# Side modulation halves moved from behind the odd levels' products to behind the values

**Trace summary.** One profiled execution on the slowest core, in us unless ns is written; L12 is line 12 of the kernel. 1 busy time (PEld: TensorE's weight loads), 2 busy tenths in 40 slices (PEclk: granted clock), 3 DMA queues, 4 the chain that ended last, 5 costly groups with the idle time before them and its releaser, 6 DMA issues. The chain is left out here.

```text
span 3472.0 us, 42690 instructions
## 1 busy us (share of the span) xinstructions
PE 2930.9 (84%) x16142; PEld 2249.8 (65%) x16142; DVE 2321.0 (67%) x3725; ACT 1053.6 (30%) x1579; POOL 969.8 (28%) x1028
## 2 busy tenths in 40 slices
PE   8899679948599879898699516777999999999999
PEld 6687368446386328685486202222998898987897
DVE  4657966687777666758866986565555655557654
ACT  3544210011100214542200101111544554546653
POOL 0000154465545660000354667776000000000000
PEclk9999689979799999998699758999999999999999
DMA  7755999999999984747999999999454454553253
GB/s 291 282 218 202 422 391 422 416 411 421 376 418 411 400 357 170 289 166 314 396 416 414 416 399 418 420 402 371 159 186 165 158 181 158 184 177 115 92 185 124
DMA packets 224554, 1034.20 MB, mean 298 GB/s; under 512 B 28816, under 2 KB 31376, under 8 KB 166288
## 3 DMA queue, kind: packets, MB, share of 16 engines
q0 software_dynamic: 147456, 536.94, 38.4%
q1 hardware_dynamic: 76944, 495.19, 38.0%
HBM read 1030.98 MB, written 1.05 MB: 297 GB/s over the span
## 5 line engine op out<-in xcount | busy, mean ns | idle before, releaser
L350 DVE TENSOR_TENSOR w_lo<-raw,w_hi 128x1024 fp32r<-128x1024 f32 (+1 forms) x460 | 551.2, 1205 | 492.6 <-ACT w_hi L337 491.7
L2145 POOL DMA_INDIRECT arena_layer<-in_peer_u,arena_layer x512 | 482.3, 942 | 1184.1 <-DVE arena_layer L2055 731.7
L2211 DVE CUSTOM_DVE_ANT_0 arena_layer<-arena_layer,ps 128x1024 f32<-128x1024 f32 x512 | 604.9, 1218 | 155.6 <-DMA arena_layer<-in_peer_u,arena_layer 125.0
L337 ACT ACTIVATE w_hi<-raw 128x1024 fp32r<-128x1024 f32 (+1 forms) x460 | 478.8, 1044 | 640.9 <-PE ps L738 637.9
L738 PE MATMUL ps<-hT_hi,w_hi 128*128 128x256 f32 x2240 | 636.3, 284 | 16.0 <-DVE hT_lo L943 6.0
L738 PE MATMUL ps<-hT_lo,w_hi 128*128 128x256 f32 x2240 | 634.8, 283 | 0.0
L738 PE MATMUL ps<-hT_hi,w_lo 128*128 128x256 f32 x2240 | 634.7, 283 | 0.0
L2207 DVE SCALAR_TENSOR_TENSOR ps<-arena_layer,ps 128x1024 f32<-128x1024 f32 x336 | 433.1, 1289 | 230.2 <-DMA arena_layer<-in_peer_v,arena_layer 218.4
L2145 POOL DMA_INDIRECT arena_layer<-in_peer_v,arena_layer x512 | 487.2, 952 | 263.9 <-DVE ps L2207 158.8
L738 PEld LDWEIGHTS ps<-hT_hi,w_hi 128*128 128x128 f32 x2240 | 430.9, 192 | 19.5 <-issue 19.5
L2245 PE MATMUL ps<-arena_layer,parts_context 128*128 128x512 f32 x704 | 346.8, 618 | 104.4 <-DMA arena_layer<-in_peer_v,arena_layer 96.6
(11 more groups left out here) (392 smaller groups left out, 3208.4 us busy)
## 6 DMA issues: line engine op xcount, KB each, us to landing
raw<-in_ffn_w_gu SPq DMA_DIRECT2D x122, 1024.0 KB
raw<-in_ffn_w_down SPq DMA_DIRECT2D x54, 1024.0 KB
raw<-in_w_ada SPq DMA_DIRECT2D x48, 1024.0 KB
raw<-in_w_in SPq DMA_DIRECT2D x44, 1024.0 KB
raw<-in_w_mod SPq DMA_DIRECT2D x40, 1024.0 KB
w_whole<-in_w_mod SPq DMA_DIRECT2D x32, 1024.0 KB
w_whole<-in_ffn_w_gu SPq DMA_DIRECT2D x32, 1024.0 KB
raw<-in_conv_w_in SPq DMA_DIRECT2D x18, 1024.0 KB
```

Of the source, the lines that this page charges most:

```text
L337: act.activation(self.hi[:, k, 0:g.chunks(t)[k] * g.cols], self.part(g, t, slot, k // 2, g.starts(t, k), g.starts(t, k + 1)), ACT.Copy).th ...
L350: dve.tensor_tensor(self.lo[:, k, 0:n], self.part(g, t, slot, k // 2, g.starts(t, k), g.starts(t, k + 1)), self.hi[:, k, 0:n].bitcast(F32) ...
L2145: gp.indirect_dma_start(self.grow[:, slot % GR, :], None, self.tables[slot // half_way], bass.IndirectOffsetOnAxis(ap=self.index[:, k:k + ...
L2211: dve.tensor_tensor_reduce(row, row, self.tile, 1.0, 0.0, ALU.mult, ALU.add, cell).then_inc(row_used.sem, 1)
```

**Timings so far.**

| what | value |
|---|---|
| median of three runs | 3469.16 us (3468.8 to 3475.76) |
| the profiled execution's own time | 3473.82 us |
| span of its profile | 3472.0 us |
| PE busy | 2930.9 us, 84% |
| DVE busy | 2321.0 us, 67% |
| ACT busy | 1053.6 us, 30% |
| side modulation products of the mixers, L833 (both layers) | 45.8 us busy, 4.0 us idle before them |

**Reference program.**

```python
mod = cond @ w_ada[l] + b_ada[l]                 # side modulation: a row times a large matrix
# HGRN2, per chunk and head
scores = jnp.einsum('bhtd,bhsd,bhtsd->bhts', q_, k_, decay)
intra = jnp.einsum('bhts,bhse->bhte', scores, v_)
# stick-breaking attention, per head
z = jnp.einsum('bhtd,bhsd->bhts', qh[:, :, t0:t1], kh[:, :, :t1]) * scale
log_1mb = jnp.where(causal, jax.nn.log_sigmoid(-z), 0.0)
after = lax.cumsum(log_1mb, axis=3, reverse=True) - log_1mb
w = jnp.where(causal, jnp.exp(jax.nn.log_sigmoid(z) + after), 0.0)
outs.append(jnp.einsum('bhts,bhsd->bhtd', w, vh[:, :, :t1]))
```

**Patch.** Of the halves behind the products of levels 1, 3 and 5, those that there were (three in layer 0, two in layer 1) go behind the values at n = 2, 4 and 6, one for each. The number of halves, and all other instructions, stay as they are.

```diff
-    BESIDE_VALUES = ((2, 3, 3, 3), (2, 3, 3, 3))
-    BESIDE_LEVELS = ((2, 1, 2, 1, 2, 1, 2, 2), (2, 1, 1, 1, 1, 0, 1, 2))
+    BESIDE_VALUES = ((2, 4, 4, 4), (2, 4, 4, 3))
+    BESIDE_LEVELS = ((2, 0, 2, 0, 2, 0, 2, 2), (2, 0, 1, 0, 1, 0, 1, 2))
```

**Effect.** The kernel needs nearly the same time, 0.16% more.

| | median | runs |
|---|---|---|
| before | 3475.70 us (3468.80 to 3481.78) | 31 |
| after | 3480.42 us (3473.63 to 3490.91) | 31 |
| ratio | 1.0016, 95% interval 1.0010 to 1.0023 | |

The changed kernel is slower by 0.16%, 4.7 us between the medians. With 31 runs in place of three the median of the kernel before is itself 6.5 us above the 3469.16 us that the prediction started from.

A forecast was written before the change was run, and what follows sets the result against it. It took the mixers to be bound by work passed between TensorE, ScalarE and VectorE, with layer 0 later paced by transfers. Gains of 1.4 us (layer 1) and 0.1 us (layer 0) took 3469.16 to 3467.7 us, range 3463.5 to 3472.5 us.

The forecast's parts named there:

- What bounds the stage: Seven levels of each layer's mixers: TensorE, ScalarE and VectorE hand work round; the chain gains about 1.0 us.
- Layer 0: the transfers' pace: Layer 0 mixers: 22 transfers, 2.56 us each, set even products and sums from about 157 us; gain 0.1 us.
- Layer 1: 0.5 to 0.9 us at each of two places, 1.4 us: Layer 1 mixers: scores start 1.0 us earlier, even products only about 0.5 us earlier; 1.4 us gained together.
- The slower way: All five places: fourth half delays even products by 1.06 us, later weight traffic adds as much; about 3479 us, slower 0.06.
- The range: Whole kernel: 3463.5 to 3472.5 us around 3467.7 us; chance 0.87 of a change within 0.2%.

The follow-up runs named there:

- its partner: Kernel before with each side-half transfer in the mixers cut to a quarter of its bytes, old order: 3471.07 us against 3474.48 us, ratio 0.9990.
- the second trace: Trace of the changed kernel timed once more with no edit, against the kernel before: 3481.98 us against 3473.16 us, ratio 1.0021.

**Why the prediction was wrong.**

The measured cause: in layer 0 the weight transfers set the pace, and each transfer can start only when one of four slots has been used. A half that moves from ahead of the scores to behind the values frees its slot later (3.6 us at the second place, 158.48 in place of 154.90 us), the next transfer into that slot is issued as much later, the DMA engines run dry for a while (55 GB/s where they ran at some 415), and TensorE waits for the halves that follow: 7.5 and 9.1 us in two traces of the changed kernel against 3.9 us before. In both traces the granted clock then fell for a while: it was 0.83 over the window from 148 to 158 us in one, and 0.67 over 178 to 188 us, near the end of the stage, in the other.

The loss is read from the part of layer 0's mixers on which the change can act, from the first L1161 product (ahead of which nothing is moved) to the copy at L1397. It took 57.26, 59.55 and 59.56 us with the new order against 52.52 and 52.95 us with the old, a mean of 6.0 us longer. With weights of a quarter of the bytes, where no transfer is late, the same move made this part 2.3 us shorter (49.52 to 47.18 us) and the kernel 7.0 us faster than its partner. In the two traces the order of the halves itself is worth some 4 us (2.3 us in layer 0, 1.75 us in layer 1). Another 3.5 us arose ahead of the first moved half, where the granted clock rose earlier; whether that recurs in every execution is not shown, so the 7.0 us are no measure of the order alone.

Point by point:

- *What bounds the stage.* That TensorE, ScalarE and VectorE pass the work round, and that ScalarE waits 1.0 us longer where a half stands ahead of the scores, held. That wait shrank from 1.41 to 0.19 us in layer 1, and in layer 0 to 0.27 us at the first place and to nothing at the others. With the small transfers each place was worth 0.8 to 0.9 us.
- *Layer 0: the transfers' pace "sets the even products", "and the order of the halves does not change it", so a gain of 0.1 us.* This is the step that failed. The pace was read as a property of the DMA engines alone, 2.56 us each. It holds only while a transfer is always waiting, and the order of the halves says when it is issued. With only layer 0's halves moved the kernel took 3479.90 us against 3473.16 us, ratio 1.0018 (1.0009 to 1.0027), a loss as large as that of the whole change. In place of a gain of 0.1 us the stage lost 6.0 us.
- *Layer 1: 0.5 to 0.9 us at each of two places, 1.4 us.* This came out at 0.3 us: the part of the stage on which the change can act took 48.22, 48.17 and 48.13 us with the new order and 48.50, 48.49 and 48.49 us with the old. The 2.1 us by which the whole stage is shorter in the first traces before and after (63.86 to 61.78 us) lie mostly (1.8 us) ahead of that part, and with only layer 1's halves moved the kernel's time showed no difference (3473.04 against 3473.16 us). The step that failed is the same as in layer 0, no term for late transfers: TensorE waits 2.3 to 2.5 us for them where it waited 0.0 us before. The gain on the engines was well sized. Without late transfers the two places gave 1.75 us (48.49 to 46.74 us), the upper end of what I had counted.
- *The slower way, 3479 us with a chance of 0.06.* Its time was near by luck: it forecast 10 us more than 3469.16 us, and the measured change is 4.7 us, on a starting median that itself moved up by 6.5 us. It also had the halves' own time as the cause and waits in the traffic as the addition. The quarter transfers keep the halves' own time and win; the waits alone turn the sign.
- *The range.* The chances put 0.87 on a change within 0.2%, and 0.16% is within it; the direction and the range missed. Of the 12.7 us between 3467.7 and 3480.42 us, 6.5 us are the starting median of three runs, which 31 runs moved from 3469.16 to 3475.70 us. The range had no room for that either.

The changed parts of the stages (6.0 us more in layer 0, 0.3 us less in layer 1) add up to 5.7 us, between the 4.7 and the 8.8 us by which the medians of the changed kernel stood above those of the kernel before in two rounds. One thing stays open. The time between the two mixers was 1199.3, 1200.1 and 1201.9 us in the three traces with layer 0's old order, 1203.0 us with one half moved, and 1202.2 to 1207.1 us in the four with the new order. Most of the difference lies between the first and the last lookup of the PEER stage (907.7 to 909.4 us against 909.9 to 914.5 us). No run isolates whether a part of that follows from the change.

The Trainium skill, "DMA: Bandwidth & Descriptors", section "Anatomy of one DMA — SWDGE (gpsimd) path", gives a transfer a fixed part of about 2 us beside the time of its bytes, an estimate of 4.4 us for one of these. These go by a hardware queue, and the trace has more: a transfer issued at 158.54 us let its half begin at 163.66 us, 5.1 us later, and in the second trace one issued at 173.00 us took 7.6 us. In the old order the DMA engines paused nowhere from 155 to 185 us.

**What to carry to other kernels.**

In a ring of buffers the use of a buffer is also the start of a transfer. Before you move a consumer, ask which transfer its end issues, how long before its own use that must be issued (here 5 to 8 us), and whether the DMA engines are already full; if they are, a gap in their issues is lost time that no engine's idle time shows beforehand. Here the gain on the engines came only with smaller transfers. More slots were not tried, nor halves moved earlier. And compare stages from the last instruction ahead of the change on: here the granted clock ahead of it made differences of 1.5 to 1.9 us in stretches in which nothing was changed.

**What the runs showed of the hardware.**

The granted clock can join in where waits come together. After TensorE had idled 2.27 and 1.34 us close to each other, it was at 0.67 in the window from 178 to 188 us, a mix of its two levels (1.2 and 2.4 GHz), and pairs of L1161 products that take 0.70 us took 1.22 us; a first wait of 0.56 and 1.40 us at 147 to 149 us in the other trace was followed by the same 1.22 us, while the like waits of 0.75 and 1.42 us in the second trace were not, nor were 1.67 and 1.39 us at 181 to 183 us in the first. In the kernel with quarter transfers and the same order it stayed at 1.00 there. The Trainium skill, "TensorE: Matmul & The Clock Gate", section "HAM oscillation — how this bites in real kernels", tells of waits for DMA that send the engine back to its low clock; by that rule a late transfer can cost more than its wait, and these traces agree in part: not every such wait was followed by the low clock, but from the first sums to the end of layer 0's mixers 4.5 us were lost (against the mean of 52.7 us of the old order) in the trace whose clock was 0.83 over 10 us, and 6.8 us in the two where it was 0.67 and 0.77.

The clock ahead of the changed part differed as well, with either order. The window from 128 to 138 us of layer 0 was at 0.83 in five of the eight traces and at 1.00 in three, one of these with layer 0's old order. The stretch from the stage's start to the first L1161 product took 15.4 to 16.1 us in the five and 13.5 to 14.6 us in the three.
